# One scalar operation instead of two in GpSimd's softmax scaling of a windowed attention

**Profile.** One profiled execution on the slowest core, in us unless ns is written; L12 is line 12 of the kernel. 1 busy time (PEld: TensorE's weight loads), 2 busy tenths in 40 slices (PEclk: granted clock), 3 DMA queues, 4 the chain that ended last, 5 costly groups with the idle time before them and its releaser, 6 DMA issues.

```text
span 3480.5 us, 42408 instructions
## 1 busy us (share of the span) xinstructions
PE 3255.9 (94%) x17466; PEld 2569.3 (74%) x17466; DVE 1551.4 (45%) x2331; ACT 1169.1 (34%) x1892; POOL 165.4 (5%) x222
## 2 busy tenths in 40 slices
PE   7898899999999899899998899999999888899998
PEld 5655587888888656688887677877888666788886
DVE  2144535434444345464555453244334456343344
ACT  3134423213223234343343532233223344332232
POOL 0012200000000012000000010000000013000000
PEclk9899999999999899999998899789999989799999
DMA  6500014333112200122222111022222110122221
GB/s 239 213 17 1 1 49 145 115 118 130 66 56 90 90 1 1 49 91 96 98 96 70 43 35 46 31 79 85 97 95 93 61 64 26 67 91 97 97 95 57
DMA packets 74030, 269.27 MB, mean 77 GB/s; under 512 B 9064, under 2 KB 9832, under 8 KB 72560
## 3 DMA queue, kind: packets, MB, share of 16 engines
q1 hardware_dynamic: 73840, 266.57, 21.8%
HBM read 264.44 MB, written 2.10 MB: 77 GB/s over the span
## 4 chain that ended last, share of the span: by engine, by line
PE 85%; DVE 7%; ACT 3%; issue 3%; DMA 1%; POOL 1%; SPq 0%; ACTq 0%; DVEq 0%
PE PS L393 63%; PE PS L1248 2%; PE PS L1225 2%; PE PS L1151 2%; PE PS L585 2%; PE PS L480 2%; DVE room L1431 1%; PE PS L1235 1%; PE PS L1205 1%; PE PS L612 1%; DMA RING<-in_stream 1%; DMA room<-in_w_ada 1%; PE PS L2859 1%; POOL room L2547 1%; DVE room L1575 1%
## 5 line engine op out<-in xcount | busy, mean ns | idle before, releaser
L393 PE MATMUL PS<-room,WHI 128*128 128x512 f32 (+1 forms) x7200 | 2047.0, 381 | 50.8 <-DVE room L678 13.8
L393 PEld LDWEIGHTS PS<-room,WHI 128*128 128x128 f32 x7200 | 1275.4, 191 | 348.8 <-issue 94.1
L393 PE MATMUL PS<-room,WLO 128*128 128x512 f32 (+1 forms) x3600 | 1248.3, 377 | 0.0
L393 PEld LDWEIGHTS PS<-room,WLO 128*128 128x128 f32 x3600 | 640.7, 191 | 127.7
L349 DVE TENSOR_TENSOR WLO<-RING,WHI 128x1024 fp32r<-128x1024 f32 x371 | 453.6, 1223 | 384.5 <-ACT WHI L340 383.6
L340 ACT ACTIVATE WHI<-RING 128x1024 fp32r<-128x1024 f32 x371 | 390.1, 1054 | 547.1 <-PE PS L393 530.1
L794 DVE SCALAR_TENSOR_TENSOR H<-PS,VEC,H 128x511 f32<-128x511 f32 (+1 forms) x132 | 83.1, 657 | 307.8 <-ACT H L772 307.8
L772 ACT ACTIVATE H<-PS,VEC 128x512 f32<-128x512 f32 (+1 forms) x132 | 88.5, 704 | 349.3 <-PE PS L393 349.3
L1225 PE MATMUL PS<-room 96*128 96x256 f32 (+1 forms) x432 | 154.3, 476 | 11.2 <-ACT SQ L1336 7.7
L737 DVE SCALAR_TENSOR_TENSOR X<-PS,MOD,X 128x512 f32<-128x512 f32 x96 | 60.5, 658 | 221.5 <-PE PS L393 221.5
L1431 DVE TENSOR_REDUCE room<-PS 128x1 f32<-128x768 f32 (+1 forms) x120 | 101.9, 849 | 99.1 <-PE PS L1225 98.6
(11 more groups left out here) (348 smaller groups left out, 2715.4 us busy)
## 6 DMA issues: line engine op xcount, KB each, us to landing
RING<-in_stream SPq DMA_DIRECT2D x370, 512.0 KB, 3.4
room<-in_w_ada SPq DMA_DIRECT2D x84, 512.0 KB, 5.7
H<-in_w_ada SPq DMA_DIRECT2D x12, 512.0 KB, 4.6
room<-in_consts SPq DMA_DIRECT2D x4, 1024.0 KB, 9.9
room<-in_wq SPq DMA_DIRECT2D x2, 1728.0 KB, 6.8
X<-in_x_in SPq DMA_DIRECT2D x2, 1536.0 KB, 10.0
room<-in_wple SPq DMA_DIRECT2D x2, 1024.0 KB, 4.8
out_dram<-H SPq DMA_DIRECT2D x8, 256.0 KB, 2.0
```

The costliest lines, as they stand in the source:

```text
L393: mm = pe.matmul(acc, wt[:, w], xt[:, k * xw + lo:k * xw + lo + q], start=(k == 0 and z == 0), stop=(k == kt - 1 and z == 2))
```

**Timings so far.**

| | us |
|---|---|
| median of 3 runs | 3482.3 |
| lowest, highest | 3472.57, 3483.24 |
| the profiled execution's own time | 3482.3 |
| its span | 3480.5 |
| PE busy | 3255.9 (94%) |
| DVE busy | 1551.4 (45%) |
| ACT busy | 1169.1 (34%) |
| POOL busy | 165.4 (5%), 222 instructions |

**Computes.**

```python
def block(args):
    j, qj = args
    kj = lax.dynamic_slice_in_dim(kp, j * WINDOW, 2 * WINDOW, axis=1)
    vj = lax.dynamic_slice_in_dim(vp, j * WINDOW, 2 * WINDOW, axis=1)
    valid = band & (j * WINDOW - WINDOW + s_idx >= 0)
    sc = jnp.einsum('btkgd,bskd->bkgts', qj, kj) * scale
    sc = jnp.where(valid, sc, -jnp.inf)
    m = jnp.maximum(jnp.max(sc, -1), sink)
    pr = jnp.exp(sc - m[..., None])
    den = jnp.sum(pr, -1) + jnp.exp(sink - m)
    pr = pr / den[..., None]
    return jnp.einsum('bkgts,bskd->btkgd', pr, vj)
```

**Patch.** In the scaling of the probabilities GpSimd's `tensor_scalar` had two operations with two scalars: times the reciprocal of its row (an operand in SBUF, one value per partition), then times the constant 1.0. Now it has one operation, times the reciprocal, and no second scalar. The number of instructions, their operands in SBUF, their sizes and all semaphores stay. The same two-operation form at L1451, in the first block's attention, is not changed.

```diff
             for a in (2 * t, 2 * t + 1) if t >= 0 else ():
                 pool.wait_ge(*rec.at(a + 1))
                 for j in range(4):
-                    ins = pool.tensor_scalar(s(a, j * 256, 256), s(a, j * 256, 256), col(REC, a, j, 1), 1.0, ALU.mult, ALU.mult)
+                    ins = pool.tensor_scalar(s(a, j * 256, 256), s(a, j * 256, 256), col(REC, a, j, 1), None, ALU.mult)
                 ins.then_inc(*normed.up())
```

**Predicted.** The prediction took the attention stage as a latency-bound loop through GpSimd's multiplications; from 3482 us, 16.4 less some 3 gave 3495, 52 gave 3534, weighed to 3500 us, range 3474 to 3535.

**After the run.** Run time went up by 0.74%.

The kernel after takes 3498.59 us (median of 9 runs, 3490.37 to 3512.78), the kernel before 3475.3 us (9 runs, 3471.63 to 3484.7). The ratio is 1.0074, 95% interval 1.0056 to 1.009: slower by 26 us (19 to 31, each ratio times 3475.3); the two medians alone lie 23 us apart. The profiled executions lie nearer to each other, with spans of 3480.5 and 3496.8 us.

The account below looks back on a forecast made before the run.

Parts of the forecast that it names:

- The loop feels each product eight times a round: Second block's last attention stage, latency-bound: the chain passes all eight GpSimd multiplications (4.71 us) of a 16.3 us round.
- The time goes by the form of the instruction and not by the number of its multiplications: GpSimd rates depend on form: two-operation 0.83 ns an element, tensor_tensor 2.1 ns.
- a routine of its own: GpSimd: one-operation form sharing the fast routine gives 3482 us; a slower routine, held likelier, adds time.
- the way to a faster time that the prediction named: At the 64 multiplications, one arithmetic stage less saves 0.1 us each, 6 us, so 3476 us; faster by over 0.3%: 0.06.
- a bracket: Price of the 64 one-operation multiplications in a slower routine: from +13 us (3495 us) to 52 us (3534 us).
- the prediction's sum: At the attention stage's multiplications: 0.26 us each, 2.05 us a round, 16.4 us over eight rounds, less some 3: +13 us.
- the lower end: Each of the 64 multiplications costs at least the tensor_tensor rate, 738 ns against 482: +13 us, 3495 us.
- Some 3 us would be kept as slack: In the attention stage, some 3 us of the added 16.4 us is absorbed where VectorE and TensorE end last anyway.

**Why the prediction was right.**

The prediction said 3500 us, slower by 18 than the 3482.3 of three runs, and the kernel takes 3498.59, slower by 23 between the medians of nine runs and by 26 (19 to 31) by their ratio. The direction and the mechanism were right; that the point came within 2 us is luck, as the kernel before came out at 3475.3 in nine runs and the increase itself was forecast too small. **The main cause is that one multiplication of 128x256 on GpSimd takes 924 ns with one operation and 482 ns with two, and that eight of them stand in every round of a loop bounded by latency.** 64 x 0.442 = 28.3 us; the stage got 28.1 us longer (117.7 to 145.9). With the fast form kept and every block simply passed over twice, which adds 24 us of GpSimd time, the program lost 0.87% (0.59 to 1.15). So the duration is enough to make the loss, and nothing else about the form is needed for it. Why one operation runs slower than two on GpSimd, no run shows.

Point by point:

- **The loop feels each product eight times a round: right for a change of this size, and too broad as said.** It was read from one round whose chain of waits ran through all eight, then the cosine product, VectorE and TensorE, and from 24.1 us in which TensorE waited for these products. Only two of seven rounds of the kernel before were like that; in the other five the chain left GpSimd after the first head's four and went through TensorE, which left room beside it. With only the second head's four made slow, the rounds rose by 1.78 us against the two (1.77 was added), by 0.9 to 1.0 against three of the five, and by 0.1 and 0 against the first and the last; the stage took 8.3 of 13.8 us added. With all eight slow the room was filled. The busy share pointed the other way, with GpSimd at 5% of the program.
- **The time goes by the form of the instruction and not by the number of its multiplications: right.** (That a form lands in a routine of its own is the prediction's picture; the runs show only the times.) The two-operation form costs (908 - 481) / 512 = 0.83 ns an element, the one-operation form (2203 - 922) / 512 = 2.50. What is left over per instruction is nearly the same, some 270 and 280 ns. The second operation may be an addition: 478 ns. That fewer operations might be quicker, the way to a faster time that the prediction named, fell.
- **The price was a bracket, and the truth lay between its ends.** At the time of a two-input tensor_tensor (738 ns) the prediction's sum was +13 us; at 1.3 us each it was +52. At 924 ns the lower end was too low: one operation on one tensor is slower than one on two, 2.50 ns against 2.14. The point of 3500 us came from weighing the two ends, not from a row; no row of the kernel before had the form. With the measured price the same sum, less its 3 us, would have said +25.
- **Some 3 us would be kept as slack: that much was kept, and the clock took it back.** In the profiled executions 28.1 of 28.3 us landed, but not evenly. The first and the seventh round grew by 1.83 and 1.84 us where 3.54 were added, so they kept 3.4 us. In the seventh, GpSimd had idled for 1.94 us before its cosine product, waiting for TensorE, and idles for 0.21 now. The five rounds between them grew by 20.9 us where 17.7 were added: 3.2 us too many. There TensorE stands idle for the first head's multiplications and is then granted a lower clock. In the stretches view (us; busy time of PE, PEld, DVE, ACT and POOL; granted clock; DMA share; GB/s), the kernel before in two rounds, as TensorE resumes after 2.1 us of idling, then the kernel after, while it waits and as it resumes:

```profile
2866.70:2869.00 2.30, 2.25 (x12) 1.69 (x13) 1.45 (x2) 1.34 (x2) 2.30 (x3) 1.00 0.00 0
2882.30:2885.90 3.60, 3.57 (x11) 2.63 (x12) 1.92 (x2) 1.30 (x2) 2.84 (x4) 0.54 0.15 27
...
2877.00:2881.70 4.70, 0.01 (x1) 0.01 (x1) 1.71 (x3) 2.51 (x7) 4.70 (x5) 0.85 0.00 0
2881.70:2886.00 4.30, 4.30 (x12) 3.09 (x13) 1.29 (x2) 0.60 (x1) 4.09 (x5) 0.50 0.35 122
```

  A granted clock of 0.50 is the 1.2 GHz level, and there the eight transposes take 1.97 us instead of 1.09 at full clock. In the kernel after, this came in every round, and the five in the middle had a granted clock of 0.83 each; in the kernel before, two of those five kept 1.00 (15.57 us) and three had 0.90 (some 16.4 us). A round of the kernel after at full clock would be 15.57 + 8 x 0.442 = 19.1 us, an estimate from those rows; the five took 19.9 to 20.4. By this estimate such a round lost some 1.1 us to the lower clock after and, against 15.57 us, some 0.5 before. The prediction had no term for this. That 28.1 lies so near to 28.3 is two terms that cancel, each read from one profiled execution of either kernel.
- **An added us on GpSimd isn't a lost us everywhere.** The same slow form put only into the first block's attention added 134.8 us of GpSimd time and moved the program by 0.01% (-0.13 to 0.15). There GpSimd had idle time of its own (91.3 us before one of its groups, 33.7 with the slow form), and TensorE's weight loads waited only 6.5 us for it in the kernel before.

The page "GPSIMD Engine Reference" of the Trainium skill, § 4.1, calls one-input work "roughly line-rate" beside two-input work. That one input is faster than two, the trace agrees for the two-operation form, 0.83 ns an element against the 2.14 ns of the two-input tensor_tensor; it disagrees for the one-operation form, with 2.50 ns. The measurement decides: the rule can't be used without looking at the form.

**What to carry to other kernels.**

On GpSimd, look up the duration of the exact form of an instruction at two sizes before changing it, and take nothing from the count of its operations: here a no-op second operation, times 1.0 or plus 0.0, is worth 0.44 us on 128x256 and 1.3 us on 128x768. Then ask whether the line sits in a loop of single steps: read who waits for it and whether the chain runs through it, since a 5% engine carried the whole cost in one stage and none of 134.8 us in another. Follow the chain through every round and not through one: here two of seven ran through all eight multiplications. Before counting slack against a delay, check whether the engine that holds the slack waits for the same delay, and what clock it was granted after such waits.

**What the runs showed of the hardware.**

- GpSimd's `tensor_scalar` with a per-partition scalar: 0.83 ns an element in the two-operation form (multiply-multiply and multiply-add alike), 2.50 ns in the one-operation form, `tensor_tensor` 2.14 ns ((1286 - 739) / 256).
- In each of the first six rounds one multiplication is about 1.0 to 1.1 us longer than the others, in both forms (up to 1540 ns against 482, 2001 against 924). VectorE's L349, which reads two SBUF tensors for 1.2 us, runs at that time. In the last two rounds L349 does not run beside the multiplications, and none of the sixteen is longer than 484 ns (927 in the kernel after). The page "SBUF — State Buffer" of the Trainium skill, § Who interferes with whom, states that a VectorE instruction with two SBUF inputs contends with a GpSimd instruction that reads SBUF. By that, the trace agrees, with about 1 us a round; no run changed L349 itself. It cost both kernels the same.
- After 4.97 us of idling TensorE had a granted clock of 0.50 in the next 4.3 us, where it was busy throughout. After 2.1 us of idling the kernel before kept 1.00 in one round and had 0.54 in the next.
